# Expert tables: plain float32 tiles beside split ones on eight cores

## The edit

Every odd unit of `in_u` is now left as it is: no high part, no low part, and TensorE multiplies the raw tile by h2T in plain float32, one `pe.matmul` in place of three. Even units of `in_u` are split as before, with the low part on VectorE. All units of `in_v` are plain, by the unsplit W, so `wthi` and `wtlo` are gone, with the functions that made them. GpSimd's `part_low` is gone. TensorE waits for the DMA of a plain unit itself. HIGHS is 4, but counts split units alone, so that it spans eight units; AHEAD stays 8. The slots at 176.125 KB and at rT's old place swap roles, since h2T is now read throughout the U stage: GATE_SLOTS is 4 for 5, H2_SLOTS 4 for 3.

```diff
 SLOTS = 14
-GATE_SLOTS = 5
-H2_SLOTS = 3
-HIGHS = 5
-AHEAD = HIGHS + 3
+GATE_SLOTS = 4
+H2_SLOTS = 4
+HIGHS = 4
+AHEAD = 2 * HIGHS
 HOT_SETS = 2
...
         sc2 = at("sc2", [P, 16, P], O + 56)
-        slot_kb = [64 + 4 * i for i in range(11)] + [180.125, 168.125, 172.125] + [160.125, 164.125, 176.125, 152, 156] + [128, 132, 148]
+        slot_kb = [64 + 4 * i for i in range(11)] + [180.125, 168.125, 172.125] + [160.125, 164.125, 152, 156] + [176.125, 128, 132, 148]
         raw = [at(f"raw{i}", [P, 2, HALF], O + kb) for i, kb in enumerate(slot_kb)]
...
         h2lo = at("h2lo", [P, DC, P], O + 132, F32R)
-        wthi = at("wthi", [P, 3, 4, P], O + 136, F32R)
-        wtlo = at("wtlo", [P, 3, 4, P], O + 142, F32R)
         actg = at("actg", [P, MID, HALF], O + 136)
...
         eqa = at("eqa", [P, PH, TOPK, TOPK], O + 160.125)
-        rT = at("rT", [P, 3, P], O + 176.125)
+        rT = at("rT", [P, 3, P], O + 124)
         gfrow = at("gfrow", [P, D], O + 188.125)
...
         q_mm, q_copied, s_mm, s_copied = sem("q_mm"), sem("q_copied"), sem("s_mm"), sem("s_copied")
-        part_high, low_dve, low_pool, slot_used = sem("part_high"), sem("low_dve"), sem("low_pool"), sem("slot_used")
+        part_high, part_low, slot_used = sem("part_high"), sem("part_low"), sem("slot_used")
         gelu_done, at_mm, at_copied, w_done = sem("gelu_done"), sem("at_mm"), sem("at_copied"), sem("w_done")
...
         hot_ready, gate_mm, gate_mul, gate_copy = sem("hot_ready"), sem("gate_mm"), sem("gate_mul"), sem("gate_copy")
-        wt_hi, wt_lo, y_done = [sem(n) for n in (
-            "wt_hi", "wt_lo", "y_done")]
+        y_done = sem("y_done")
         block = ctx.enter_context(nc.Block())
...
             return low_part[slot[n]][:]
+        def is_split(n):
+            return n < U_UNITS and n % 2 == 0
+
+        def splits_to(n):
+            return sum(is_split(i) for i in range(n + 1))
+
+        split_units = [n for n in range(UNITS) if is_split(n)]
+
         def high_of(n):
-            return high_part[:, n % HIGHS]
-
-        def on_vector(n):
-            return n % 2 == 0
+            return high_part[:, (splits_to(n) - 1) % HIGHS]
         @block.sync
...
                         mod_diag(s // 2 - 1)
-            def part_low(n):
-                pool.wait_ge(part_high, n + 1)
-                pool.tensor_tensor(low_of(n), raw_of(n), high_of(n).bitcast(F32), ALU.subtract).then_inc(low_pool, 1)
-
             def gate_early(j):
...
                 pool.tensor_tensor(x, x, gate[j % 2][:, :, 0:4 * EARLY], ALU.mult).then_inc(gate_mul, 1)
-            for n in range(UNITS):
-                if not on_vector(n):
-                    part_low(n)
-                j = n - AHEAD - 4 * (EARLY - 1)
-                if 0 <= j < G_STEPS:
-                    gate_early(j)
+            for j in range(G_STEPS):
+                gate_early(j)
         @block.tensor
...
             def part_ready(n):
-                if on_vector(n):
-                    pe.wait_ge(low_dve, sum(on_vector(i) for i in range(n + 1)))
+                if is_split(n):
+                    pe.wait_ge(part_low, splits_to(n))
                 else:
-                    pe.wait_ge(low_pool, sum(not on_vector(i) for i in range(n + 1)))
+                    pe.wait_ge(slot_in[slot[n]], 16 * loads[n])
             def gates(j):
...
                         k = 2 * (n % 4) + i
-                        mm = exact3(ps[:, bank, :], h2hi[:, k], h2lo[:, k], high_of(n)[:, i], low_of(n)[:, i],
-                                    k == 0, k == DC - 1)
+                        if is_split(n):
+                            mm = exact3(ps[:, bank, :], h2hi[:, k], h2lo[:, k], high_of(n)[:, i], low_of(n)[:, i],
+                                        k == 0, k == DC - 1)
+                        else:
+                            mm = pe.matmul(ps[:, bank, :], h2T[:, k], raw_of(n)[:, i], start=(k == 0), stop=(k == DC - 1))
                     mm.then_inc(slot_used, 1)
...
                 g, n = i2 // 4, U_UNITS + i2
-                if i2 % 4 == 0:
-                    pe.wait_ge(wt_lo, g + 1)
+                if i2 == 0:
+                    pe.wait_ge(gate_mul, G_STEPS)
+                if i2 % 4 == 0 and g >= EARLY:
+                    pe.wait_ge(w_done, turn_of(g) - EARLY + 1)
                 part_ready(n)
                 for half in range(2):
-                    mm = exact3(ps[:, 2 + half, :], wthi[:, g % 3, i2 % 4], wtlo[:, g % 3, i2 % 4],
-                                high_of(n)[:, half], low_of(n)[:, half], i2 == 0, i2 == NK - 1)
+                    mm = pe.matmul(ps[:, 2 + half, :], W[:, i2], raw_of(n)[:, half], start=(i2 == 0), stop=(i2 == NK - 1))
                 mm.then_inc(slot_used, 1)
...
             def high(n):
+                if n >= UNITS or not is_split(n):
+                    return
                 act.wait_ge(slot_in[slot[n]], 16 * loads[n])
-                if n >= HIGHS:
-                    act.wait_ge(slot_used, n - HIGHS + 1)
+                if splits_to(n) > HIGHS:
+                    act.wait_ge(slot_used, split_units[splits_to(n) - 1 - HIGHS] + 1)
                 act.activation(high_of(n).rearrange("p a n -> p (a n)"), raw_of(n).rearrange("p a n -> p (a n)"), ACT.Copy).then_inc(part_high, 1)
...
             act.wait_ge(q_mm, 1)
-            for n in range(HIGHS):
+            for n in range(AHEAD - 2):
                 high(n)
...
                 act.activation(qT2[:, 4 * b:4 * b + 4].rearrange("p j n -> p (j n)"), ps[:, 4 + b, :], ACT.Copy).then_inc(q_copied, 1)
-            for n in range(HIGHS, AHEAD):
+            for n in range(AHEAD - 2, AHEAD):
                 high(n)
...
                                ps[:, j % 2, :].rearrange("p (t e) -> p t e", t=4)[:, :, 4 * EARLY:NK], ACT.Copy).then_inc(gate_copy, 1)
-            def weights_high(g):
-                if g < EARLY:
-                    act.wait_ge(gate_mul, G_STEPS)
-                else:
-                    act.wait_ge(w_done, turn_of(g) - EARLY + 1)
-                if g >= 3:
-                    act.wait_ge(slot_used, U_UNITS + 4 * (g - 2))
-                act.activation(wthi[:, g % 3].rearrange("p e t -> p (e t)"), W[:, 4 * g:4 * g + 4].rearrange("p e t -> p (e t)"),
-                               ACT.Copy).then_inc(wt_hi, 1)
             for g in range(U_GROUPS):
...
                     keep_act(g)
-                if g == U_GROUPS - 2:
-                    act.wait_ge(at_mm, turn_of(U_GROUPS - 3) + 1)
-                    weights_high(0)
-                    weights_high(1)
                 for i in range(4):
...
                     keep_act(g - 1)
-            for g in range(U_GROUPS):
-                if g + 2 < U_GROUPS:
-                    weights_high(g + 2)
-                for n in range(U_UNITS + 4 * g + AHEAD, min(U_UNITS + 4 * g + AHEAD + 4, UNITS)):
-                    high(n)
             row_norm(x3, x3sq, 2)
...
                 for _ in range(n):
-                    while not on_vector(done[0]):
+                    while not is_split(done[0]):
                         done[0] += 1
                     i = done[0]
-                    dve.wait_ge(part_high, i + 1)
-                    dve.tensor_tensor(low_of(i), raw_of(i), high_of(i).bitcast(F32), ALU.subtract).then_inc(low_dve, 1)
+                    dve.wait_ge(part_high, splits_to(i))
+                    dve.tensor_tensor(low_of(i), raw_of(i), high_of(i).bitcast(F32), ALU.subtract).then_inc(part_low, 1)
                     done[0] += 1
...
                 while done[0] < unit:
-                    if on_vector(done[0]):
+                    if is_split(done[0]):
                         lows(1)
...
                 dve.tensor_tensor(x, x, ps[:, 6 + i % 2, :], ALU.mult).then_inc(w_done, 1)
-            def weights_low(g):
-                dve.wait_ge(wt_hi, g + 1)
-                dve.tensor_tensor(wtlo[:, g % 3], W[:, 4 * g:4 * g + 4], wthi[:, g % 3].bitcast(F32), ALU.subtract).then_inc(wt_lo, 1)
             dve.wait_ge(gate_copy, G_STEPS)
...
                     gate_late(i)
-                if g == U_GROUPS - 2:
-                    weights_low(0)
-                    weights_low(1)
-                lows_to(4 * g + AHEAD + 4)
+                lows_to(min(4 * g + AHEAD + 4, U_UNITS))
             gate_late(U_GROUPS - 1)
-            for g in range(U_GROUPS):
-                if g + 2 < U_GROUPS:
-                    weights_low(g + 2)
-                lows_to(min(U_UNITS + 4 * g + AHEAD + 4, UNITS))
             dve.wait_ge(slot_used, UNITS)
```

## The computation

```python
q = (xb @ w_q).reshape(128, 8, 2, 128)
s = einsum('thpd,hpnd->thpn', q, sub_keys)
sv, si = top_k(s, 16)
cand = sv[:, :, 0, :, None] + sv[:, :, 1, None, :]
cv, ci = top_k(cand.reshape(128, 8, 256), 16)
e = i1 * 128 + i2                       # i1, i2 picked out of si by ci
gate = softmax(cv)
act = gelu(einsum('thkd,td->thk', u_emb[e], xb))
out = einsum('thk,thkd->td', gate * act, v_emb[e])
```

## The kernel as it stood

| What | us |
|---|---|
| Median of 3 runs | 1051.3 |
| Lowest and highest run | 1050.42, 1051.74 |
| Profiled execution, slowest core (core 3), span | 1057.6 |
| Spans of its 8 cores | 1040.6 to 1057.6 |

### Its profile

How to read it: one execution, slowest core, us unless ns; L and a number is a source line. 1 busy time by engine, 2 the same in 40 slices (tenths; PEclk the granted TensorE clock), 3 DMA queues, 4 the chain that set the end, 5 groups by cost and what they waited for, 6 DMA issues and landing times.

```text
span 1057.6 us, 12024 instructions; the slowest of 8 cores (1040.6 to 1057.6 us)
## 1 busy us (share of the span) xinstructions
PE 880.7 (83%) x4489; PEld 692.0 (65%) x4489; DVE 790.7 (75%) x964; ACT 527.8 (50%) x813; POOL 544.2 (51%) x256
## 2 busy tenths in 40 slices
PE   6099999988989799879978786778898888878884
PEld 2086878567989698359756565666776565555563
DVE  2997855059658623213999999999798999959996
ACT  4145013845534332233856665555675666546663
POOL 0250000089086180002977656565797878758883
PEclk9599999999989989889989899888898999989998
DMA  8920258012526430993978684444699999999980
GB/s 265 320 89 1 100 197 300 1 63 80 180 61 160 119 146 14 287 355 120 328 248 272 209 271 156 124 147 132 196 310 314 303 268 253 239 230 288 307 273 21
DMA packets 62958, 204.85 MB, mean 194 GB/s; under 512 B 5298, under 2 KB 10034, under 8 KB 61748
## 3 DMA queue, kind: packets, MB, share of 16 engines
q1 hardware_dynamic: 62900, 204.08, 62.6%
HBM read 203.53 MB, written 0.52 MB: 193 GB/s over the span
## 4 chain that ended last, share of the span: by engine, by line
DVE 52%; PE 32%; DMA 8%; ACT 4%; POOL 2%; issue 1%; SPq 1%; DVEq 0%; ACTq 0%
DVE low_part L1568 21%; PE ps L661 10%; DVE hot L1659 8%; DVE wtlo L1677 6%; DMA raw<-in_v 5%; PE ps L667 3%; PE ps L561 3%; PE ps L562 3%; PE ps L563 3%; PE ps L873 3%; DMA ada<-in_adaT 2%; DVE hot L1655 2%; PE ps L828 1%; PE ps L859 1%; DMA XH<-in_adaT 1%
## 5 line engine op out<-in xcount | busy, mean ns | idle before, releaser
L535 POOL TENSOR_TENSOR low_part<-raw,high_part 128x1024 fp32r<-128x1024 f32 x128 | 371.4, 2911 | 185.1 <-ACT high_part L1210 185.0
L1210 ACT ACTIVATE high_part<-raw 128x1024 fp32r<-128x1024 f32 x256 | 270.3, 1061 | 149.5 <-PE ps L563 104.9
L1568 DVE TENSOR_TENSOR low_part<-raw,high_part 128x1024 fp32r<-128x1024 f32 x128 | 269.8, 2130 | 34.3 <-ACT high_part L1210 34.3
L561 PE MATMUL ps<-high_part,wthi 128*128 128x512 f32 x256 | 108.9, 425 | 44.1 <-DVE low_part L1568 39.2
L561 PE MATMUL ps<-high_part,h2hi 128*128 128x512 f32 x256 | 113.9, 445 | 21.9 <-DVE low_part L1568 20.1
L563 PE MATMUL ps<-high_part,h2lo 128*128 128x512 f32 x256 | 106.5, 416 | 0.0
L562 PE MATMUL ps<-low_part,h2hi 128*128 128x512 f32 x256 | 106.3, 415 | 0.0
L562 PE MATMUL ps<-low_part,wthi 128*128 128x512 f32 x256 | 102.7, 401 | 0.0
L563 PE MATMUL ps<-high_part,wtlo 128*128 128x512 f32 x256 | 102.5, 401 | 0.0
L561 PEld LDWEIGHTS ps<-high_part,wthi 128*128 128x128 f32 x256 | 49.4, 193 | 78.0 <-issue 41.7
L1677 DVE TENSOR_TENSOR wtlo<-W,wthi 128x512 fp32r<-128x512 f32 x32 | 85.0, 2659 | 2.1 <-ACT wthi L1244 2.1
(11 more groups left out here) (301 smaller groups left out, 1687.5 us busy)
## 6 DMA issues: line engine op xcount, KB each, us to landing
raw<-in_u SPq DMA_DIRECT2D x128, 512.0 KB, 5.8
raw<-in_v SPq DMA_DIRECT2D x128, 512.0 KB, 21.5
XH<-in_adaT SPq DMA_DIRECT2D x32, 512.0 KB, 5.4
wg<-in_w_own SPq DMA_DIRECT2D x4, 2048.0 KB, 9.6
wq<-in_w_q SPq DMA_DIRECT2D x2, 4096.0 KB, 36.0
ada<-in_adaT SPq DMA_DIRECT2D x3, 2048.0 KB, 22.1
XH<-in_xT SPq DMA_DIRECT2D x2, 2048.0 KB, 14.5
wraw<-in_w_kv SPq DMA_DIRECT2D x4, 1024.0 KB, 17.3
```

Of the source, the lines that this page charges most:

```text
L535: pool.tensor_tensor(low_of(n), raw_of(n), high_of(n).bitcast(F32), ALU.subtract).then_inc(low_pool, 1)
L561: pe.matmul(o, wh, xh, start=start, stop=False)
L1210: act.activation(high_of(n).rearrange("p a n -> p (a n)"), raw_of(n).rearrange("p a n -> p (a n)"), ACT.Copy).then_inc(part_high, 1)
L1568: dve.tensor_tensor(low_of(i), raw_of(i), high_of(i).bitcast(F32), ALU.subtract).then_inc(low_dve, 1)
```

## Timing with the edit

New time over old: 0.9581, so faster.

The changed kernel takes 1009.8 us in the median of 5 runs (1005.3 to 1043.5), the kernel before on the same chip 1051.7. The ratio is 0.9581, with a 95% interval of 0.9552 to 0.9609: 4.2% faster, where 5.6% were forecast. (Ratios leave out disturbed executions, in which the cores of one die had a lower clock than the others, as in the run of 1043.5, where cores 0 to 3 had 0.88 to 0.90 on the mean and the others 0.94, or in one of 1094.7 of the kernel before, where four cores had a mean of 0.81 over their whole span.)

The account below looks back on a forecast made before the run. VectorE, slowed beside GpSimd, was taken to pace the V stage, with TensorE the bound there after the change. Terms -17 - 30 + 2 - 16 = -61 us, taken as -59 from 1051.3, gave 992 us, range 975 to 1010.

Parts of the forecast that it names:

- First part of the U stage: From the first U matmul to the first gate product: 6.7 to 6.8 us per group, -17 us; ends nothing and -20.
- denser searches: 3 us added in the first part of the U stage for places where VectorE's searches are denser.
- one or two stretches: TensorE's clock held at 0.81 for only a part of the kernel: 1010 to 1045 us, chance 0.09.
- Gate steps: 31 steps in the middle of the U stage fall from 3.87 to 2.9 us each, -30 us.
- The ends of -42 and -10: Range for the gate steps' gain; a step is 2.5 us without GpSimd's product on VectorE, 3.3 with it each time.
- Last part: U stage after the gate steps, 32 units at 7.35 us per group: 59 us against 56.7 before, +2.
- V stage: All 128 units plain, TensorE sets the pace at 1.72 us each: 222 us against 238.6 before, -16.
- The price of a plain product: TensorE takes 0.86 us per plain 128x512 product, so 1.72 us per plain unit against 1.38 for a split one.
- The DMAs' cover: V stage: the table's loads stay ahead of TensorE, with only about 10 us to spare.
- the rival: The DMAs bound the V stage, the whole table coming at 2.29 us per unit: 1028 us, chance 0.07.
- Scale: Carrying the sum of -61 us on the profiled 1057.6 over to the median runs as -59 on 1051.3.
- The clock held throughout: TensorE held at 0.81 from 499 us on, through U and V stages: 1085 us, chance 0.17.

## Afterwards

### Why the prediction came out as it did

- **First part of the U stage, the step that missed.** I took 6.8 us for a group, from TensorE's pace and VectorE's searches, and got -17 where -3 came. The pace itself was right: 16 x 6.8 = 108.8 us, and the cores at full clock took 108.7. The 6 us on top of it, 3 of them for denser searches, were not needed: at full clock the part gains 23 us. What I left out of the likeliest case was the clock: at 0.81 the part takes 128.5 us. I had the row for it, core 6 at 0.81, and made it a rival that holds for both stages (0.17) or for one or two stretches (0.09, 1010 to 1045 us). The second is what happened, in one stretch, with a median of 1009.8 us, just outside its bounds and just inside those of the forecast (975 to 1010). That the forecast's own range holds the result is luck: its end for this part, nothing won, was meant for VectorE's searches, and the clock brought it about. That a core of the kernel before stood at 0.81 in just this stretch, and its time did not show it, was reason to put it into the forecast for this stage alone, some 14 to 20 us (the miss, and 128.5 - 108.7), which gives 1006 to 1012.
- **Gate steps.** 2.81 us for 2.9 forecast. The cause is shown, not only argued: GpSimd's operation put back alone brings the 119 us back. The ends of -42 and -10 don't both follow from the steps that they were given for: 3.3 us a step is -18.
- **Last part.** 56.4 us for 59 forecast; a small gain where I had a small loss.
- **V stage.** 219.8 + 1.2 us, on cores that never waited, for 222. The price of a plain product, 0.86 us, held in every run, and the stage was paced by TensorE. The DMAs' cover, 10 us by my count, ran out on one core of eight, the slowest, where the matmuls waited 4.1 us and the stage took 6 us more, and by more when the V stage was changed alone; the rival was real, but small.
- **Scale.** Stages add up to -48 us in the profiled executions and -42 in the medians. I carried 59 of the 61 us over to the runs. But the profiled execution of before stood 6 us over its median and that of after almost on its own, so most of those 6 us should have been taken off.
- **The clock held throughout** (1085 us) did not come: 1.00 in the whole V stage on seven cores, at 200.00 of 200 us busy from 780 to 980 us, and 0.99 on core 5, which waited in it. The Trainium skill's "TensorE: Matmul & The Clock Gate" (section "Part 1: The HAM clock gate") has a limiter at 13/16 once three cores of a die run dense matmuls. The level agrees with the 0.81. Its condition does not fit the profiled executions: there four cores of each die are dense together in the V stage, at 1.00, and where the clock is low, two cores of a die can have it while the other two have not.

### What to carry to other kernels

VectorE and GpSimd on one job in the same stretch are not two engines: price either of them beside the other before giving GpSimd a half, and try the version in which only VectorE and ScalarE split, and only as many tiles as they cover; that gave the fastest kernel here. When a change moves the bound from VectorE to TensorE, read the granted clock of every core in that stretch of the kernel before, since a low clock there costs nothing yet, and may afterwards. A term paced by TensorE should be given at both clocks.

### What the runs showed of the hardware

- The clock of 0.81 comes in pairs of cores (0 and 1, 2 and 3, 4 and 5, 6 and 7) that change within a few us of each other, and starts between 430 and 475 us, in code that the change does not touch. Where it was firm it ended at 600 to 628 us whatever TensorE did in between: queries narrow or wide, tiles split or not, even 11 us of idleness. On another chip it went to and fro instead. The same program had none of it in another execution: 988.6 us against 1002 to 1004 for the one with the contiguous table. What sets it off stays open: it came without the mix of tiles and without the small query products, and a pause did not end it, but no run produced it or prevented it at will.
- The low clock was there before the change as well. On the two chips where it was firm or absent by pairs, the mean clocks point to it in 31 of 100 pairs of cores of the kernel before (about 0.92, beside 0.945) and in 35 of 104 of the changed forms that were run there without extra subtractions in the U stage (about 0.94, beside 0.97). On the chip of the result one pair of four had it in the profile before, and all four after; whether the change makes it likelier there is not known.
- A plain float32 product of 128x512 costs 0.86 us, and as three float32r ones 0.69; with low parts made by VectorE alone, alternating the two was the best that was tried, in both stages.
